# Keeping five heads of the query weights from tile 1 on, and passing the last mixes' weights through a half-sized buffer

### What is the reference?

```python
ya = oa.reshape(n, s, WIDTH_A) @ w_a                  # 512 x 1024
yb = ob.reshape(n, s, WIDTH_B) @ w_b                  # 512 x 1024
merged = jax.nn.sigmoid(ga) * ya + jax.nn.sigmoid(gb) * yb
h = x + merged @ w_o                                  # 1024 x 1024
hn = rms_norm(h, g_ffn)
y = h + peer(hn, w_pq, sub_keys, u_tab, v_tab)
# peer: per token and head, in all 128 experts a token
q = (xn @ w_q).reshape(t, PEER_HEADS, 2, PEER_HALF)   # w_q: 1024 x 2048
s = jnp.einsum('thpc,pnc->thpn', q, sub_keys)         # then top 16 of the sums, softmax
u = jnp.take(u_tab, eb, axis=0)                       # rows of 1024 f32
act = gelu(jnp.einsum('cd,ced->ce', xb, u))
v = jnp.take(v_tab, eb, axis=0)
out = jnp.einsum('ce,ced->cd', gates * act, v)
```

### What does the change do?

Heads 1 to 4 of `w_pq` are loaded into the two mix buffers as soon as tile 1's out has been computed, and head 0 into `w_q0` after the last head of tile 0; they stay there, so tile 1 reads all its query weights from the kept buffers. The third batch of mixes no longer has those buffers. Its weights pass, one column half at a time, through four pieces of 4 KB a partition in places of tiles 0 and 1 (hidden and residual of tile 0, hidden of tile 1, and `O`); each of the four loads waits for the products with the one before it. Tile 2's mix moves from places 55 to 75 to places 72 to 78, next to the other two. The u ring widens from 4 to 8 buffers at quad 52 in place of 44, and the heads of tile 2, tile 3 and the samples start 3, 2 and 1 places later. A place with number x has quad x - 29 in it.

```diff
-    return SLOT0 + {1: 20, 2: 51, 3: 75, SAMPLE: 99}[t] + {1: 4, SAMPLE: 2}.get(t, 3) * h
+    return SLOT0 + {1: 20, 2: 54, 3: 77, SAMPLE: 100}[t] + {1: 4, SAMPLE: 2}.get(t, 3) * h
...
-    for t, (a, b, c, d, e) in {..., 1: (38, 39, 41, 42, 43), 2: (55, 56, 58, 74, 75),
-                               SAMPLE: (70, 71, 73, 76, 77), 3: (72, 73, 75, 78, 79)}.items():
+    for t, (a, b, c, d, e) in {..., 1: (38, 39, 41, 42, 43), 2: (72, 74, 75, 76, 78),
+                               SAMPLE: (72, 74, 76, 77, 78), 3: (73, 75, 76, 77, 79)}.items():
...
-WIDER_U, WIDER_V, WIDEST_V = 44 * QUAD, 56 * QUAD, 80 * QUAD
+WIDER_U, WIDER_V, WIDEST_V = 52 * QUAD, 56 * QUAD, 80 * QUAD
...
+        late = [a.rearrange("p (k n) -> p k n", k=2) for a in (GT[:, 0, 0:D], GT[:, 0, D:2 * D], GT[:, 1, 0:D], O)]
+        def mix_weights(t, c, k):
+            return late[k // 2][:, k % 2, :] if BATCH[t] == 2 else w_mix[c][:, k, :]
...
+            def late_weights(tables, c):
+                rows = [table[:, k:k + 2, c * CHUNK:(c + 1) * CHUNK] for table in tables for k in range(0, 8 // len(tables), 2)]
+                for at, src in zip(late, rows):
+                    sp.dma_start(at, src).then_inc(S["late_in"], 16)
...
             query_weights(7)
-            branch_weights(2, 0)
-            branch_weights(2, 1)
+            filled(sp, "out", 1, 0, 0)
+            kept_weights(1)
+            kept_weights(2)
+            filled(sp, "out", 1, 1, 0)
+            kept_weights(3)
+            kept_weights(4)
+            filled(sp, "query", 0, PH - 1, 0)
+            kept_weights(0)
             sp.dma_start(gate_a[SAMPLE][0:DEC, :], g_scratch[:, 0:D]).then_inc(S["ga_in"], 16)
-            query_weights(PH)
-            query_weights(PH + 1)
-            query_weights(PH + 2)
-            x_again(2)
-            query_weights(PH + 3)
-            query_weights(PH + 4)
             sp.wait_ge(S["onorm"], 2 * TILES - 1)
             kept_weights(5)
-            filled(sp, "query", 1, 4, 0)
-            kept_weights(0)
...
             answer(0)
+            sp.wait_ge(S["held"], 1)
+            emptied(sp, "post", TILES - 1, 0)
+            emptied(sp, "post", TILES - 1, 1)
+            sp.wait_ge(y_out[0], 16)
+            late_weights((w_a_v, w_b_v), 0)
+            filled(sp, "branches", 3, 0, 1)
+            late_weights((w_a_v, w_b_v), 1)
+            x_again(2)
+            filled(sp, "branches", 3, 1, 1)
+            late_weights((w_o_v,), 0)
             x_again(SAMPLE)
-            out_weights(2, 0)
-            out_weights(2, 1)
             x_again(3)
             filled(sp, "out", 3, 0, 0)
-            kept_weights(1)
-            kept_weights(2)
-            filled(sp, "out", 3, 1, 0)
-            kept_weights(3)
-            kept_weights(4)
+            late_weights((w_o_v,), 1)
...
                 elif U_AT[s] == 4:
-                    pool.wait_ge(S["u_used"], SLOTS)
-                elif U_AT[s] == 5:
-                    pool.wait_ge(y_out[0], 16)
-                elif U_AT[s] == 6:
-                    pool.wait_ge(S["held"], 1)
-                elif U_AT[s] == 7:
-                    emptied(pool, "post", TILES - 1, 0)
-                    emptied(pool, "post", TILES - 1, 1)
+                    filled(pool, "out", 3, 1, 0)
...
-                        pe.wait_ge(S[f"ab_in{c}"], 32 * (BATCH[t] + 1))
+                        if BATCH[t] < 2:
+                            pe.wait_ge(S[f"ab_in{c}"], 32 * (BATCH[t] + 1))
+                        else:
+                            pe.wait_ge(S["late_in"], 64 * (c + 1))
...
-                        pe.wait_ge(S[f"out_in{c}"], 16 * (BATCH[t] + 1))
+                        if BATCH[t] < 2:
+                            pe.wait_ge(S[f"out_in{c}"], 16 * (BATCH[t] + 1))
+                        else:
+                            pe.wait_ge(S["late_in"], 64 * (c + 3))
...
-                        ring = PH * t + h < PH + 5
+                        ring = t == 0
```

More of the change, by code:

```diff
@@ L129, in layout @@
     put(SLOT0 + 41, "post", TILES - 1)
-    for t, (a, b, c, d, e) in {0: (17, 18, 19, 19, 20), 1: (38, 39, 41, 42, 43), 2: (55, 56, 58, 74, 75),
-                               SAMPLE: (70, 71, 73, 76, 77), 3: (72, 73, 75, 78, 79)}.items():
+    for t, (a, b, c, d, e) in {0: (17, 18, 19, 19, 20), 1: (38, 39, 41, 42, 43), 2: (72, 74, 75, 76, 78),
+                               SAMPLE: (72, 74, 76, 77, 78), 3: (73, 75, 76, 77, 79)}.items():
         put(a, "branches", t, 0)
@@ L222 @@
 BATCH = {t: i for i, ts in enumerate(BATCHES) for t in ts}
-MIX_ORDER = {t: i for i, t in enumerate((0, 1, 2, SAMPLE, 3))}
+MERGED_AT = {0: 2, 1: 4, 2: 8, SAMPLE: 9, 3: 10}
 def ring(slots, buffers):
@@ L398, in hybrid_step_kernel @@
                   "id_in", "es_in", "es_out", "es_in_s", "es_out_s", "sg", "swm", "tT", "kd", "eps", "g_out", "ga_in", "gb_in",
-                  "eV", "vi", "wS", "sel", "copies_b", "held"):
+                  "eV", "vi", "wS", "late_in", "sel", "copies_b", "held"):
             sem(n)
@@ L516, in branch_weights @@
                 else:
-                    filled(sp, "out", BATCHES[batch - 1][-1], c, 0)
+                    filled(sp, "out", 0, c, 0)
                 cols = slice(c * CHUNK, (c + 1) * CHUNK)
@@ L532, in x_again @@
             def x_again(t):
-                sp.wait_ge(S["merged"], 2 * MIX_ORDER[t] + 2)
+                sp.wait_ge(S["merged"], MERGED_AT[t])
                 n = P if t < TILES else DEC
@@ L1153, in _ @@
                             for k in range(4):
-                                last = nc.tensor.matmul(b[0:n, :], outs[:, 4 * br + k, :], w_mix[c][:, 4 * br + k, :],
+                                last = nc.tensor.matmul(b[0:n, :], outs[:, 4 * br + k, :], mix_weights(t, c, 4 * br + k),
                                                         start=(k == 0), stop=(k == 3))
@@ L1159, in _ @@
                         n = P if t < TILES else DEC
-                        pe.wait_ge(S["merged"], 2 * MIX_ORDER[t] + 2)
+                        pe.wait_ge(S["merged"], MERGED_AT[t])
                         for half in range(2):
@@ L1174, in _ @@
                         for k in range(KO):
-                            last = nc.tensor.matmul(b[0:n, :], mT[t][:, k, 0:n], w_mix[c][:, k, :],
+                            last = nc.tensor.matmul(b[0:n, :], mT[t][:, k, 0:n], mix_weights(t, c, k),
                                                     start=(k == 0), stop=(k == KO - 1))
@@ L1184, in _ @@
                         t, h = at
-                        ring = PH * t + h < PH + 5
+                        ring = t == 0
                         if ring:
-                            pe.wait_ge(S["wq0_in"], 16 * (PH * t + h + 1))
-                        elif t <= 2:
+                            pe.wait_ge(S["wq0_in"], 16 * (h + 1))
+                        elif t == 1:
                             pe.wait_ge(wq_in[h], 16 if h < PH - 1 else 32)
```

### Where does the old version spend its time?

The page is one execution under the profiler, slowest core; times in us unless marked ns, Lnnn a source line. Parts: engine busy times, 40 slices in busy tenths (PEclk is TensorE's granted clock), DMA queues, the critical chain, the costliest instruction groups (busy, mean ns, idle before and its releaser), DMA issues.

```text
span 1925.3 us, 18803 instructions
## 1 busy us (share of the span) xinstructions
PE 1401.0 (73%) x5438; PEld 642.9 (33%) x5438; DVE 1215.9 (63%) x3335; ACT 369.7 (19%) x906; POOL 1065.0 (55%) x1082
## 2 busy tenths in 40 slices
PE   8999988885894788665899566756666676645557
PEld 5444434452442344222234222323323233311111
DVE  1015343268766757666766687888778888978552
ACT  2113433222222232111111111211111212110001
POOL 3020000037565667675656777767777777767773
PEclk9999998987897879777999788878888788877669
DMA  9999995879899989999999999999999999999996
GB/s 322 370 331 354 360 334 192 267 249 334 336 400 399 342 325 406 356 402 393 367 394 360 403 409 409 409 409 410 409 409 409 409 409 404 402 387 409 409 410 256
DMA packets 227303, 710.66 MB, mean 369 GB/s; under 512 B 21288, under 2 KB 46792, under 8 KB 227176
## 3 DMA queue, kind: packets, MB, share of 16 engines
q0 software_dynamic: 166912, 612.40, 82.5%
q1 hardware_dynamic: 60288, 97.05, 14.5%
HBM read 704.84 MB, written 72.65 MB: 404 GB/s over the span
## 4 chain that ended last, share of the span: by engine, by line
DMA 39%; PE 23%; issue 14%; POOL 11%; DVE 10%; ACT 1%; SPq 0%; POOLq 0%; DVEq 0%; ACTq 0%
DMA XS<-in_peer_u_dram,e_all 18%; DMA arena<-in_peer_u_dram,e_all 10%; DMA WR<-in_peer_v_dram,arena 6%; POOL WR L666 5%; PE bank L947 5%; PE bank L1076 4%; PE bank L1059 4%; POOL XS L666 3%; DVE XS L1458 3%; DMA GT<-in_peer_u_dram,e_all 3%; PE bank L1154 2%; POOL arena L666 2%; PE bank L1175 1%; DMA WR<-out_dram 1%; POOL GT L666 1%
## 5 line engine op out<-in xcount | busy, mean ns | idle before, releaser
L1059 PE MATMUL bank<-WR,arena 128*64 128x512 f32 x1728 | 513.0, 736 | 285.3 <-DMA WR<-in_peer_v_dram,arena 263.5
L666 POOL DMA_INDIRECT WR<-in_peer_v_dram,arena x432 | 421.3, 975 | 198.4 <-issue 135.4
L666 POOL DMA_INDIRECT XS<-in_peer_u_dram,e_all x258 | 272.5, 1056 | 239.4 <-issue 84.0
L1059 PEld LDWEIGHTS bank<-WR,arena 128*64 128x64 f32 x1728 | 147.2, 166 | 594.8 <-issue 547.0
L1458 DVE SCALAR_TENSOR_TENSOR XS<-XS,bank 128x1024 f32<-128x1024 f32 x144 | 174.8, 1221 | 96.4 <-DMA XS<-in_peer_u_dram,e_all 92.8
L1458 DVE SCALAR_TENSOR_TENSOR GT<-GT,bank 128x1024 f32<-128x1024 f32 x126 | 152.4, 1220 | 81.9 <-DMA GT<-in_peer_u_dram,e_all 79.1
L1458 DVE SCALAR_TENSOR_TENSOR XS<-XS,GT 128x1024 f32<-128x1024 f32 x114 | 138.5, 1225 | 88.2 <-DMA XS<-in_peer_u_dram,e_all 87.2
L666 POOL DMA_INDIRECT GT<-in_peer_u_dram,e_all x126 | 122.8, 975 | 49.4 <-issue 33.2
L666 POOL DMA_INDIRECT arena<-in_peer_u_dram,e_all x128 | 127.6, 997 | 40.7 <-issue 37.5
L1076 PE MATMUL bank<-WR,XS 128*128 128x512 f32 x256 | 117.6, 614 | 14.6 <-ACT GT L813 14.3
L1458 DVE SCALAR_TENSOR_TENSOR arena<-arena,bank 128x1024 f32<-128x1024 f32 x90 | 109.8, 1220 | 10.7 <-DMA arena<-in_peer_u_dram,e_all 7.3
(11 more groups left out here) (231 smaller groups left out, 2054.3 us busy)
## 6 DMA issues: line engine op xcount, KB each, us to landing
out_dram<-in_cache_a_k_dram POOLq DMA_DIRECT2D x8, 4064.0 KB, 55.1
out_dram<-in_cache_a_v_dram POOLq DMA_DIRECT2D x8, 4064.0 KB, 54.4
WR<-in_w_in_dram SPq DMA_DIRECT2D x8, 2048.0 KB, 25.5
GT<-in_w_peer_q_dram SPq DMA_DIRECT2D x14, 1024.0 KB, 16.5
WR<-in_w_out_dram SPq DMA_DIRECT2D x6, 2048.0 KB, 17.8
WR<-in_peer_v_dram,arena POOLq DMA_INDIRECT x432, 14.9
WR<-in_w_branch_a_dram SPq DMA_DIRECT2D x6, 1024.0 KB, 8.9
WR<-in_w_branch_b_dram SPq DMA_DIRECT2D x6, 1024.0 KB, 11.9
```

The source lines that it names most:

```text
L666: nc.gpsimd.indirect_dma_start(dst, None, table, bass.IndirectOffsetOnAxis(ap=idx, axis=0))\
L1059: last = nc.tensor.matmul(b[c][R * j:R * j + R, :], diag[p // QUAD % 4][:, s % 4, :], V[V_AT[s]][:, c * CHUNK:(c + 1) * CHUNK], start=Fals ...
```

### How long did it take before?

| what | before |
|---|---|
| median of three runs | 1926.61 us |
| the profiled execution: its own time, its span | 1927.1 us, 1925.3 us |
| DMA: moved, mean rate over the span | 710.66 MB, 369 GB/s |
| gathers (software queue): moved, share of 16 engines | 612.40 MB, 82.5% |
| loads and stores (hardware queue): moved, share | 97.05 MB, 14.5% |
| TensorE busy | 1401.0 us (73%) |
| VectorE busy | 1215.9 us (63%) |
| GpSimd busy | 1065.0 us (55%) |
| chain that ended last: DMA, TensorE, issue, GpSimd, VectorE | 39%, 23%, 14%, 11%, 10% |

### Faster or slower?

The edit cost 1.9% of the run time.

The changed kernel takes 1962.33 us (median of four runs, 1961.3 to 1963.72), against 1924.87 us for the kernel before in the runs beside it. The ratio is 1.0191, with a 95% interval of 1.0167 to 1.0215: it is slower by some 37 us. The profiled execution took 1962.73 us, with a span of 1960.5 us.

What follows compares the result with a forecast made beforehand. It took the DMA queues to bound this part, TensorE nearly as full. Added 36 + 14 - 7 us, less 12.8 for bytes, some 10 for the stretch behind and some 8 for the DMA meanwhile: 12 us slower, 1938 us, range 1908 to 1962.

Steps and rivals of the forecast that it cites:

- Bytes, -12.8 us: Five loads of 1024 KB go, 5.24 MB in all, which at 409 GB/s are 12.8 us less.
- 4 MB that leave the stretch behind, -10 us: The stretch behind the last mixes carries 4 MB of weights less, counted as some 10 us less.
- Four waits of about 9 us, 36 us: In the mixes, TensorE waits about 9 us for each of four 2 MB loads sharing one buffer: 36 us added.
- Some 8 us for what the DMA does meanwhile: Some 8 us taken off the added time for what the DMA does meanwhile.
- Tile 2's branch steps, +14 us in the stretch and half of it given back: Two steps of 7.13 us move into the full stretch of the mixes: 14 us added, about half returned where they stood.
- The way to the other side, 1914 us by bytes alone: Buffers keep the queues full during the waits, so bytes alone decide: about 1914 us; faster by over 0.2% had chance 0.34.

Runs made afterwards that it cites:

- The plan alone: The kernel before with only the new places of mixes and heads and the u ring widened at quad 52, its buffers and loads kept: 1943.41 us, ratio 1.0094.

### Why the direction was right and the size too small

The main cause of the 37 us is that TensorE stops for four weight loads that share one buffer: the first waits for a place that tile 0's result still holds, the three others for the products with the load before. With the loads still issued but waited for by nobody, the kernel took 1916.33 us in place of 1962.33: the stops cost 46 us. The second cause is the new order: with the places of the change alone and the old buffers, the kernel took 1943.41 us against 1925.4, 18 us more. Against these 64 us stand 27 us, the distance between the kernel with the new order alone and the one whose loads nobody waits for, which differ in the loads and their places: 46 + 18 - 27 = 37.

The prediction forecast a slower kernel, which is what came, and named the chain of loads as the reason. Its sum was 12 us, a third of what was measured, and the time lies just above its range, which ended at 1962 us. What failed is the size of the three terms that it added: the waits cost 46 us and not 36, moving tile 2's branches 18 and not 7, and the 8 us that the DMA was to gain meanwhile did not come. Point by point:

- **Bytes, -12.8 us, and 4 MB that leave the stretch behind, -10 us: right in sum, not part by part.** Together 22.8 us; the two kernels compared above are 27 us apart in their medians and 23.2 us in their profiles. Counted from the end of tile 1's last out product to the transposes of tile 3's attention, the part ahead of the mixes became 18 to 25 us shorter (332.5 us with the new order alone; 307.9, 310.5 and 314.7 us in three kernels with the changed loads, 320.0 us in a fourth that fetches 1 MB of the late weights there), where 12.8 were counted; the part behind became 6.1 us shorter, where 10 were counted. Why the part ahead gains more than its bytes stays open. 4 MB of weights more in the stretch of the mixes cost nothing there (154.8 and 154.3 us), since TensorE was its limit (98.8 of 100 us busy with the new order alone, the DMA at 283 GB/s in the first half of them). A byte was worth its time only where the DMA was the limit.
- **Four waits of about 9 us, 36 us: 10 us too small, and the first load is what it missed.** The stops were 31.26, 6.58, 15.05 and 1.56 us. The prediction gave all four the same condition, "only when three tiles' products with the one before are done". The first has no load before it: it hangs on tile 0's result, whose store was issued at 909.4 and landed at 916.1, and a load of 15.9 us followed. Without waiting for the first load alone the kernel took 1943.5 us, 18.8 us less; not 31, since TensorE then waited 9.7 us for VectorE to empty its banks. The three others, forecast at 27 us, stopped TensorE for 23.2 us and cost 27.
- **"Some 8 us for what the DMA does meanwhile": nothing of it came.** The queues were full during the first stop, up to 930 us, but empty from about 935 to 955 us, as TensorE first had three tiles' branch steps to do. Behind the mixes the changed kernel took 874.0 us and the one whose loads nobody waits for 873.9 us: what was gathered in the stops gave nothing back. Each stop of 6.58 us and more also slowed the next products: 12 of them took 8.10 us right after the first stop and 5.42 us later in the same chain. In TensorE's own account of the stretch its waits grow by 43.3 us from the kernel whose loads nobody waits for to the changed one (21.0 to 64.3 us), and the stretch by 48.4 us (154.3 to 202.7 us): the slower products are most of the rest.
- **Tile 2's branch steps, +14 us in the stretch and half of it given back: +18 us net.** The prediction took the DMA as the limit of this stretch, with TensorE nearly as full. But in the kernel before TensorE was already busy for 49.59 of 50 us from 1000 to 1050 us, with the DMA at 358 GB/s, so added products lengthened it in full. The plan alone makes the stretch 22.8 us longer (154.8 in place of 132.0 us): two steps of 7.1 us, a transposing step of 1.1 us, and 6.5 us more of waits, the new one being the 10.55 us for VectorE at the banks. Where the steps had stood nothing came back (332.5 us in place of 332.0 from tile 1's last out product to the transposes): from 700 to 900 us the DMA ran at 386 GB/s while TensorE had been busy 141 of 200 us. Some 5.5 us came back behind the mixes (880.0 in place of 885.5 us). The narrower u ring is little of this term: with the ring of before the new order still took 1939.97 us.
- **The way to the other side, 1914 us by bytes alone:** this is near what the kernel does when nobody waits for the loads, 1916.33 us. In the changed kernel the buffers did keep the queues full during the first stop, but behind it the queues stood empty for some 20 us, so bytes alone didn't decide.

The Trainium skill, in DMA: Bandwidth & Descriptors, section Rules for kernel authors, advises to issue a load early, compute, and wait on its semaphore late. This trace agrees, by what happens where it isn't done: in the kernel before the first out product followed with no gap on weights issued 25 us ahead (946.9, used at 971.7 us), and in the changed one the third load, issued at 1004.5 us, was asked for at 1008 us and stopped TensorE for 15.05 us.

### What carries over to other kernels?

Saving bytes was worth time here only in stretches that the DMA bounds, and a buffer given up for it must not turn a load made ahead into one that is waited for: here 5.24 MB and better places for 8 MB brought some 27 us and four stops took 46 us. When a load moves into a place that other data leave, follow what frees that place back to its last writer or reader, here a store of a result that came just then. And work moved from one stretch into another was not given back where it had stood, since its engine was not the limit there.

### What did the runs show of the hardware that was not expected?

The DMA is not idle during the first stop but after it: 197 to 419 GB/s up to some 935 us, while TensorE stands, and then 0, 0, 0 and 12 GB/s in the four slices of 5 us in which TensorE works off the products that had waited.

After each of the three longer stops TensorE's first products run at half speed: single products of 1222 ns against the usual 592 ns, the lower of its two clock levels (1.2 and 2.4 GHz) after it had done nothing for 31.26 us; the granted clock of 900 to 950 us is 0.66, and 1.00 from 950 to 1050 us with the new order alone, where it was busy for 98.8 of 100 us.

The u ring at 4 or 8 buffers made 3.4 us of difference over eight quads (1943.41 and 1939.97 us, with overlapping intervals); TensorE was as full with either, 49.3 and 49.5 of 50 us.
